# Finding each expert's 64 tokens in two halves of 256 columns and merging the sorted lists

### What does this kernel compute?

```python
def expert_choice_ffn(x, w_router, b_router, w_gate, w_up, w_down):
    cap = EC_FACTOR * s // N_EXPERTS                       # 64
    logits = jnp.einsum('bsd,de->bse', x, w_router) + b_router
    aff = jax.nn.softmax(logits, axis=-1)
    g, idx = lax.top_k(aff.transpose(0, 2, 1), cap)        # per expert, over the tokens
    xs = jax.vmap(lambda xb, ib: xb[ib])(x, idx)
    hg = jnp.einsum('becd,edf->becf', xs, w_gate)
    hu = jnp.einsum('becd,edf->becf', xs, w_up)
    y = jnp.einsum('becf,efd->becd', jax.nn.silu(hg) * hu, w_down)
    y = y * g[..., None]
    # ... scatter-add of y to the chosen tokens
```

### Which lines change?

The softmax's token tiles are laid into columns so that one transpose of 64 columns puts tokens 0 to 255 of the 16 experts on partitions 0 to 15 and tokens 256 to 511 on partitions 32 to 47 (the partitions between hold zeros). The eight rounds then run on 64 partitions and 256 columns and give two sorted lists of 64 for each expert. The greater of entry n of one list and entry 63-n of the other, over all n, are the expert's 64 greatest: six operations make values and indices of it behind two copies.

```diff
@@ -441,11 +441,17 @@
         hr_tok = at("hr_tok", [P, TB, D], 80 * K)
 
         logit_t = at("logit_t", [N_EXP, S], 196 * K)
-        aff_t = at("aff_t", [N_EXP, S], 198 * K)
+        aff_t = at("aff_t", [CAP, S // 2], 198 * K)
         R = 176 * K
-        aff = at("aff", [P, TB, N_EXP], R)
-        top_v = at("top_v", [N_EXP, P], R + 256)
-        top_i = at("top_i", [N_EXP, CAP], R + 768, U32)
+        aff = at("aff", [P, TB, 2 * N_EXP], R)
+        top_v = at("top_v", [N_EXP, P], R + 512)
+        B = 204 * K + 512
+        half_v = at("half_v", [CAP, CAP], B)
+        half_i = at("half_i", [CAP, CAP], B + 256, U32)
+        half_f = at("half_f", [CAP, CAP], B + 512)
+        other_v = at("other_v", [N_EXP, CAP], B + 768)
+        other_f = at("other_f", [N_EXP, CAP], B + 1024)
+        kept = at("kept", [N_EXP, CAP], B + 1280)
         top_f = at("top_f", [N_EXP, P], R + 1024)
         slot_gain = at("slot_gain", [P, N_EXP], R + 1536)
         slot_id = at("slot_id", [P, N_EXP], R + 1600)
@@ -961,7 +967,7 @@
             act.wait_ge(routed, KB)
             act.activation(logit_t[:], bank[3][0:N_EXP, :], ACT.Copy).then_inc(logit_ready, 1)
             act.wait_ge(soft_in, 1)
-            act.activation(aff[:], aff[:], ACT.Exp).then_inc(soft_exp, 1)
+            act.activation(aff[:, :, 0:N_EXP], aff[:, :, 0:N_EXP], ACT.Exp).then_inc(soft_exp, 1)
             def hidden_units(e):
 
                 act.wait_ge(gate_mm, e + 1)
@@ -1255,8 +1261,8 @@
                 last = pe.transpose(bank[1][:, N_EXP * t:N_EXP * t + N_EXP], logit_t[:, P * t:P * t + P], ident[0:N_EXP, 0:N_EXP])
             last.then_inc(logit_tok, 1)
             pe.wait_ge(aff_ready, 1)
-            for t in range(TB):
-                last = pe.transpose(bank[2][0:N_EXP, P * t:P * t + P], aff[:, t, :], ident[:])
+            for b in range(2):
+                last = pe.transpose(bank[2][0:CAP, P * b:P * b + P], aff[:, 2 * b:2 * b + 2, :].rearrange("p a e -> p (a e)"), ident[:])
             last.then_inc(aff_ps, 1)
             pe.wait_ge(top_ready, 2)
             pe.transpose(bank[3][:, 0:N_EXP], top_v[:], ident[0:N_EXP, 0:N_EXP])
@@ -1588,34 +1594,46 @@
 
             scale_h((0, 1))
 
+            link(dve.memset(aff[:], 0.0))
             dve.wait_ge(bias_in, 16)
             dve.wait_ge(logit_tok, 1)
+            real = aff[:, :, 0:N_EXP]
             for t in range(TB):
-                last = dve.scalar_tensor_tensor(aff[:, t, :], bank[1][:, N_EXP * t:N_EXP * t + N_EXP], stat[:, 20 + t:21 + t], route_b[:],
+                last = dve.scalar_tensor_tensor(aff[:, 2 * (t % 2) + t // 2, 0:N_EXP], bank[1][:, N_EXP * t:N_EXP * t + N_EXP], stat[:, 20 + t:21 + t], route_b[:],
                                                 ALU.mult, ALU.add)
             link(last)
-            link(dve.tensor_reduce(row_stat[:, 0, :], aff[:], AX.X, ALU.max))
-            dve.tensor_tensor(aff[:], aff[:], row_stat[:, 0, :].unsqueeze(2).broadcast_to([P, TB, N_EXP]), ALU.subtract).then_inc(soft_in, 1)
+            link(dve.tensor_reduce(row_stat[:, 0, :], real, AX.X, ALU.max))
+            dve.tensor_tensor(real, real, row_stat[:, 0, :].unsqueeze(2).broadcast_to([P, TB, N_EXP]), ALU.subtract).then_inc(soft_in, 1)
             scale_h((2,))
             dve.wait_ge(soft_exp, 1)
-            link(dve.tensor_reduce(row_stat[:, 1, :], aff[:], AX.X, ALU.add))
+            link(dve.tensor_reduce(row_stat[:, 1, :], real, AX.X, ALU.add))
             link(dve.reciprocal(row_stat[:, 2, :], row_stat[:, 1, :]))
-            dve.tensor_tensor(aff[:], aff[:], row_stat[:, 2, :].unsqueeze(2).broadcast_to([P, TB, N_EXP]), ALU.mult).then_inc(aff_ready, 1)
+            dve.tensor_tensor(real, real, row_stat[:, 2, :].unsqueeze(2).broadcast_to([P, TB, N_EXP]), ALU.mult).then_inc(aff_ready, 1)
             scale_h((3,))
             dve.wait_ge(tok_ready, 1)
             dve.wait_ge(aff_ps, 1)
 
             for r in range(CAP // 8):
-                v8, i8 = top_v[:, 8 * r:8 * r + 8], top_i[:, 8 * r:8 * r + 8]
-                left = bank[2][0:N_EXP, :] if r == 0 else aff_t[:]
+                v8, i8 = half_v[:, 8 * r:8 * r + 8], half_i[:, 8 * r:8 * r + 8]
+                left = bank[2][0:CAP, 0:S // 2] if r == 0 else aff_t[:]
                 link(dve.max(v8, left))
                 link(dve.max_index(i8, v8, left))
                 if r < CAP // 8 - 1:
                     link(dve.match_replace(aff_t[:], v8, left, -1.0))
-            for r in range(2):
-                last = dve.tensor_copy(top_f[:, CAP * r:CAP * r + CAP], top_i[:])
-            last.then_inc(top_ready, 1)
-            dve.tensor_copy(top_v[:, CAP:2 * CAP], top_v[:, 0:CAP]).then_inc(top_ready, 1)
+
+
+            def twice(t):
+                return t[0:N_EXP, :].unsqueeze(1).broadcast_to([N_EXP, 2, CAP])
+
+            pairs = "e (a n) -> e a n"
+            dve.tensor_copy(other_v[:], half_v[2 * N_EXP:3 * N_EXP, ::-1])
+            link(dve.tensor_copy(half_f[:], half_i[:]))
+            dve.tensor_tensor(kept[:], half_v[0:N_EXP, :], other_v[:], ALU.is_ge)
+            link(dve.tensor_scalar(other_f[:], half_f[2 * N_EXP:3 * N_EXP, ::-1], float(S // 2), None, ALU.add))
+            dve.tensor_tensor(top_v[:].rearrange(pairs, a=2), twice(half_v), twice(other_v), ALU.max).then_inc(top_ready, 1)
+            link(dve.tensor_tensor(half_f[0:N_EXP, :], half_f[0:N_EXP, :], other_f[:], ALU.subtract))
+            link(dve.tensor_tensor(half_f[0:N_EXP, :], half_f[0:N_EXP, :], kept[:], ALU.mult))
+            dve.tensor_tensor(top_f[:].rearrange(pairs, a=2), twice(half_f), twice(other_f), ALU.add).then_inc(top_ready, 1)
             dve.wait_ge(top_ps, 1)
             for i in range(2):
                 last = dve.tensor_copy(slot_tok[CAP * i:CAP * i + CAP, :], bank[3][CAP * i:CAP * i + CAP, N_EXP + i:2 * N_EXP:2])
```

### What does the profiler show before the change?

How to read it: one execution, slowest core, us unless ns; L and a number is a source line. 1 busy time by engine, 2 the same in 40 slices (tenths; PEclk the granted TensorE clock), 3 DMA queues, 4 the chain that set the end, 5 groups by cost and what they waited for, 6 DMA issues and landing times.

```text
span 1091.0 us, 12551 instructions
## 1 busy us (share of the span) xinstructions
PE 965.8 (89%) x4995; PEld 590.7 (54%) x4995; DVE 443.3 (41%) x757; ACT 312.5 (29%) x573; POOL 36.1 (3%) x30
## 2 busy tenths in 40 slices
PE   5899999987999999999998199999997999888884
PEld 4788776855677888888775033333332333323221
DVE  3631577676673324344522703232332232323224
ACT  4722556544664332334333001010100010100004
POOL 0180000000000000000000000000000000000000
PEclk9999999988999999999999599999998999999998
DMA  9422110213100632232296699999999999999992
GB/s 283 146 85 89 52 65 20 63 39 116 39 2 2 162 111 98 96 102 91 79 420 273 231 369 426 428 381 432 425 431 427 429 427 428 427 429 429 427 424 90
DMA packets 55461, 258.88 MB, mean 237 GB/s; under 512 B 4317, under 2 KB 33402, under 8 KB 42746
## 3 DMA queue, kind: packets, MB, share of 16 engines
q1 hardware_dynamic: 53978, 253.56, 58.9%
q0 software_dynamic: 1152, 4.19, 1.1%
q10 hardware_dynamic: 288, 0.53, 0.2%
HBM read 254.08 MB, written 4.19 MB: 237 GB/s over the span
## 4 chain that ended last, share of the span: by engine, by line
PE 68%; DMA 16%; DVE 8%; ACT 4%; issue 3%; SPq 1%; ACTq 0%; DVEq 0%; POOLq 0%
PE bank L1301 13%; PE bank L1024 10%; PE bank L1026 10%; PE bank L1025 10%; DMA gu_w<-in_w_up 8%; PE bank L1326 8%; DMA gu_w<-in_w_gate 3%; DMA down_w<-in_w_down 3%; PE bank L1282 2%; PE bank L1067 2%; PE bank L1101 2%; PE bank L1058 2%; PE bank L1154 1%; PE bank L1156 1%; PE bank L1155 1%
## 5 line engine op out<-in xcount | busy, mean ns | idle before, releaser
L1301 PE MATMUL bank<-gu_w,xs_t 128*64 128x512 f32 x1024 | 232.6, 600 | 16.4 <-DMA gu_w<-in_w_gate 15.3
L1301 PEld LDWEIGHTS bank<-gu_w,xs_t 128*64 128x64 f32 x1024 | 70.8, 138 | 161.1 <-issue 137.4
L1385 DVE TENSOR_TENSOR w_lo<-w_raw,w_hi 128x2048 fp32r<-128x2048 f32 (+4 forms) x71 | 97.4, 1372 | 143.0 <-ACT w_hi L784 142.9
L1024 PE MATMUL bank<-nt_hi,w_hi 128*128 128x512 f32 x336 | 135.5, 403 | 3.6 <-DVE nt_lo L1545 1.9
L1026 PE MATMUL bank<-nt_hi,w_lo 128*128 128x512 f32 x336 | 131.2, 390 | 0.0
L1025 PE MATMUL bank<-nt_lo,w_hi 128*128 128x512 f32 x336 | 131.0, 390 | 0.0
L1326 PE MATMUL bank<-down_w,hidden_t 128*64 128x512 f32 x480 | 112.4, 619 | 13.5 <-DMA down_w<-in_w_down 7.5
L1639 DVE TENSOR_TENSOR h_tok<-bank,h_tok 128x512 f32<-128x512 f32 x120 | 74.4, 681 | 25.8 <-PE bank L1282 25.8
L784 ACT ACTIVATE w_hi<-w_raw 128x2048 fp32r<-128x2048 f32 (+4 forms) x71 | 80.5, 1137 | 10.5 <-PE bank L1156 7.4
L1326 PEld LDWEIGHTS bank<-down_w,hidden_t 128*64 128x64 f32 x480 | 34.3, 142 | 80.9 <-issue 66.0
L1024 PEld LDWEIGHTS bank<-nt_hi,w_hi 128*128 128x128 f32 x336 | 63.1, 188 | 21.8 <-issue 9.2
(11 more groups left out here) (257 smaller groups left out, 1349.9 us busy)
## 6 DMA issues: line engine op xcount, KB each, us to landing
gu_w<-in_w_gate SPq DMA_DIRECT2D x32, 2048.0 KB, 26.9
gu_w<-in_w_up SPq DMA_DIRECT2D x32, 2048.0 KB, 32.5
down_w<-in_w_down SPq DMA_DIRECT2D x30, 2048.0 KB, 19.7
w_raw<-in_w_in SPq DMA_DIRECT2D x22, 1024.0 KB, 5.0
w_raw<-in_w_mem_kv SPq DMA_DIRECT2D x4, 1024.0 KB, 10.2
w_raw<-in_w_out SPq DMA_DIRECT2D x4, 1024.0 KB, 4.9
last_down<-in_w_down_last SPq DMA_DIRECT2D x4, 1024.0 KB, 23.9
x_tok<-in_x SPq DMA_DIRECT2D x4, 512.0 KB, 11.9
```

What stands on the lines that cost most here:

```text
L1024: pe.matmul(ps, l_hi, r_hi, start=(k == 0), stop=False)
L1301: last = pe.matmul(bank[m][CAP * hf:CAP * hf + CAP, :], xs_t[:, 4 * c + k, rows], gu_w[i][2 * m + c][:, k, HALF * hf:HALF * hf + HALF], st ...
L1385: dve.tensor_tensor(w_lo[j % 2][:, part], w_raw[j % 2][:, part], w_hi[j % 2][:, part].bitcast(F32), ALU.subtract).then_inc(w_lo_ready, end ...
```

### How fast was the old version?

| | us |
|---|---|
| median of 3 runs | 1096.83 |
| the profiled execution, its own time | 1092.84 |
| its span in the trace | 1091.0 |
| TensorE busy | 965.8 (89%) |
| VectorE busy | 443.3 (41%) |
| ScalarE busy | 312.5 (29%) |
| search, first MAX8 to last FIND_INDEX8 | 600.60 to 618.04 |
| first gather issued | 620.12 |
| first gate matmul | 626.64 |

### What was expected?

The prediction took the VectorE search as the only work on the chain, with a DMA-bound weight stream behind it that moves with it. Sum: 6.1 + 0.2 - 1.2 = 5.1 us, so 1096.8 - 5.1 = 1091.7 us, range 1089.8 to 1094.8.

### Faster or slower?

Faster: a run takes 0.52% less time than it did.

The kernel with the change takes 1091.32 us (median of 9 runs, 1086.48 to 1092.92) against 1096.52 us of the kernel before (median of 9 runs, 1090.69 to 1100.29). The ratio is 0.9948 with a 95% interval of 0.9924 to 0.9972: faster by 0.5%, 5.2 us by the medians, and by between 3 and 8 us at the interval's ends.

What follows compares the result with a forecast made beforehand.

Steps and rivals of the forecast that it cites:

- everything loaded ahead has landed before the search ends: Weight loads issued ahead of the search: all landed before it ends; the next load is issued only at 630.86 us.
- Search, 6.1 us saved at 0.27 us an instruction: Top-64 search on VectorE: 256 columns instead of 512 save about 0.27 us on each of 23 instructions, 6.1 us.
- a 64-column cast for 140 ns: VectorE timing: with 690 ns for a 512-column operation, it gave roughly 1.2 ns a column and about 60 ns fixed.
- still less a column and more fixed: Search instructions on VectorE: as a longer form they may cost under 1.2 ns a column and over 60 ns fixed.
- More partitions cost nothing: Search on VectorE: using more partitions than the 16 before should add no time.
- Transposes, 0.2 us saved: Affinities ahead of the search: two transposes in place of four save 0.2 us.
- Merge, 1.2 us added: Behind the search: eight operations merging the lists take 1.6 us to the transpose, where 0.44 us lay before; 1.2 us more.
- The memset costs nothing: Memset of the affinities: it falls into VectorE's wait for the logits and adds no time.
- An earlier search moves the weight stream and the end by as much: Expert stage: the weight stream waits for the first expert's matmuls to use a buffer, so the whole gain reaches the end.
- The prediction's sum of 5.1 us: Whole kernel: 6.1 us from the search plus 0.2 from transposes less 1.2 for the merge, all on the chain.

### Why was the prediction right?

The predicted time was 1091.7 us, between 1089.8 and 1094.8; 1091.32 us were measured, at a ratio of 0.9948 (0.9924 to 0.9972) to the kernel before. The main cause of the gain is the shorter search: its 23 instructions (8 MAX8, 8 FIND_INDEX8, 7 MATCH_REPLACE8) take 420, 410 and 400 ns on 256 columns instead of 682, 674 and 664 ns on 512, and the search 11.42 us instead of 17.47. One step did not hold, that everything loaded ahead has landed before the search ends; for this change it cost nothing.

Below, stages and ends are counted from the softmax's first operation on VectorE, since its start lies between 595.6 and 603.4 us over the profiled executions for reasons ahead of the change. "The first load" is the first 2 MB weight load that waits until the expert matmuls have used a buffer; the weight stream runs from it to the end. Point by point:

- **Search, 6.1 us saved at 0.27 us an instruction.** Measured 6.05 us at 0.262 to 0.264. The prediction took a 64-column cast for 140 ns, but the 0.28 us of its row hold two casts that overlap; each takes 175 to 183 ns. By 179 ns and the 690 ns of a 512-column operation it would have been 1.14 ns a column and about 106 ns fixed instead of 1.2 and 60. The prediction allowed for still less a column and more fixed, and that is what the search shows: with 128 columns MAX8 took 286 ns, which makes 1.02 to 1.05 ns a column and about 155 ns fixed. The fixed part is why halving the columns takes off 38% of the instruction and not 50%. The Trainium skill, "VectorE: DVE Perf Modes", section on the TRN2 errata, gives (N+151)/0.96 ns for an fp32 tensor_tensor. An estimate by this formula for the three lengths is 691, 424 and 291 ns; the traces' MAX8 rows lie 1 to 2% below it.
- **More partitions cost nothing.** The line through 286 and 420 ns, both on 64 partitions, leads to 688 ns at 512 columns, and 682 ns were measured there on 16 partitions. Only the value loads rose, from 79 to 83 ns, 0.06 us over 15 of them.
- **Transposes, 0.2 us saved.** 0.20 us measured, with 64 columns in two transposes instead of 16 in four.
- **Merge, 1.2 us added.** Mis-sized: 1.44 us. Its eight operations take 1.88 us to the transpose, where 1.6 were estimated: they start 0.19 to 0.25 us after one another, and the transpose starts 0.33 us after the last. With the merge left out, this stretch fell to 0.48 us, but of the 1.40 us only 0.44 reached the end: the gather met the last of the loads issued ahead and took 0.52 us longer, and 0.54 us went to TensorE's clock, on which more below.
- **The memset costs nothing.** It ran at 599.56 us, and VectorE still waited 0.49 us for the logits behind it.
- **An earlier search moves the weight stream and the end by as much.** This was the step that mattered most. The stream itself is moved as a whole: from the first load to the end it is 460.14 us before and 460.11 after. With the search run twice, 11.43 us longer, the kernel took 1103.03 us (1.0077 of the kernel before, 1.0049 to 1.0105), and the end moved 11.71 us. Ahead of the first load the step holds less exactly: the first gate matmul came 4.90 us earlier and the first load 4.30, for the reason given below.
- **Everything loaded ahead has landed before the search ends.** This step failed. It was read from the kernel before, where the last of these loads lands at about 615.1 us while its search runs to 618. In the kernel after the search ends at 614.65 us, from 612 to 616 the engines still move 418 GB/s, and the last load lands at about 617.5. It cost nothing only because the gather is issued later still, at 618.15, and takes 4.36 us against 4.47 before. Cut the search further and the collision is there: with one round of eight left, the gather was issued 10.43 us earlier, took 10.94 us, and the end came only 4.52 us earlier (the kernel took 1088.56 us, 0.9928 of the kernel before). With the last two weight loads put behind that gather it took 4.45 us again. In the 10.94 us the gather was slowed and not held back to the end: from 609 to 613 us its packets took 23 to 25% of the DMA engines' time and the loads' 72 to 73%. The Trainium skill, "DMA: Bandwidth & Descriptors", section on queues, rings and completion order, says that a DMA engine goes round between the queue rows that have work, a packet at a time; these shares agree with it.

What the prediction left out is TensorE's clock. From the first gate matmul to the first load it took 4.82 us instead of 4.22, which took back 0.6 us. Busy time by 1 us stretches, the kernel before and then the kernel after (third number from the end: granted clock):

```profile
626.00:627.00 1.00, 0.97 (x5) 0.51 (x5) 0.94 (x2) 0.00 (x0) 0.11 (x1) 0.50 0.00 0
627.00:628.00 1.00, 1.00 (x4) 0.23 (x2) 0.34 (x1) 0.00 (x0) 0.82 (x1) 0.63 0.00 0
628.00:629.00 1.00, 1.00 (x8) 0.35 (x6) 0.00 (x0) 0.00 (x0) 0.00 (x0) 1.00 0.58 86
```

```profile
624.00:625.00 1.00, 0.97 (x5) 0.43 (x5) 0.94 (x2) 0.00 (x0) 0.19 (x1) 0.50 0.00 0
625.00:626.00 1.00, 1.00 (x4) 0.24 (x2) 0.27 (x1) 0.00 (x0) 0.75 (x1) 0.50 0.00 0
626.00:627.00 1.00, 1.00 (x4) 0.24 (x2) 0.00 (x0) 0.00 (x0) 0.00 (x0) 0.56 0.65 82
627.00:628.00 1.00, 1.00 (x8) 0.38 (x6) 0.00 (x0) 0.00 (x0) 0.00 (x0) 1.00 0.76 299
```

TensorE had been nearly idle for the whole search, and the granted clock is 0.50 (1.2 GHz) when the gate matmuls begin, at 626.64 and 624.57 us. The 0.63 and 0.56 of the stretches in which it rises put its return to 1.00 (2.4 GHz) at 1.1 us after that in the kernel before and 2.3 us after it in the kernel after. That is 1.2 us more at half the clock, or 0.6 us of matmul time, which is the whole difference. Five more kernels, each the kernel after with the search or what follows it changed, bear it out, in one execution each:

| kernel | clock back at 1.00, us after the first gate matmul | first gate matmul to the first load, us | the second less half of the first |
|---|---|---|---|
| before | 1.1 | 4.22 | 3.7 |
| search on 128 columns | 1.5 | 4.42 | 3.7 |
| one search round of eight, last two loads behind the gather | 2.2 | 4.76 | 3.7 |
| after | 2.3 | 4.82 | 3.7 |
| one search round of eight | 2.8 | 5.05 | 3.7 |
| merge left out | 3.4 | 5.36 | 3.7 |
| search run twice | 4.1 | 5.73 | 3.7 |

Why the clock comes back sooner or later is not shown. The longest search has the latest return, but the kernel before, with the second longest, has the soonest, so the 0.6 us are not shown to belong to the change.

By the stages, then, the traces show 4.33 us of gain, in one execution of each kernel, within the measured interval of 3 to 8 us. The prediction's sum of 5.1 us is 0.8 us larger: 0.24 us are the merge and 0.6 the clock; the other terms are each within 0.1 us. That the medians' 5.2 us lie nearer to 5.1 is in part luck, since the stage ahead of the router scatters by more than that; how much of the difference between 4.33 and 5.2 us is this scatter was not resolved. The gain of 0.52% also lies so close to half a per cent that the side on which it fell was open beforehand: the prediction gave 0.40 to "faster by over 0.5%" and 0.56 to "within 0.5%".

### What carries over to other kernels?

Split a serial search over idle partitions: an instruction's time falls with the columns only, down to its fixed part. So the next halving gained half of the last one's (3.06 us after 6.05, measured in a kernel that simply left half of the tokens out), while one merge costs 1.4 us; the merge of four lists that such a kernel would need was not built. When a stream of loads saturates the DMA engines but starts on a compute event, the end moves with that event: 11.7 us later for 11.4 us of added search, 4.3 us earlier for a first gate matmul 4.9 us earlier. Ask also what will be in flight when a small dependent transfer comes earlier: here every further microsecond off the search is partly given back by a slower gather (1.0 of 2.8 us with the search on 128 columns, 6.6 of 10.4 us with one round of eight). Putting the last two loads behind the gather removed that and brought the first gate matmul 6.4 us forward, but only 2.6 us of it reached the end, as the stream behind the gather was longer. And an engine that idled through the stretch that is shortened may start at its lower clock: TensorE ran its first 1.1 to 4.1 us of gate matmuls at 1.2 GHz.

### What did the runs show of the hardware?

MAX8, FIND_INDEX8 and MATCH_REPLACE8 on 512, 256 and 128 columns of f32 took 682, 420, 286 ns; 674, 410, 277 ns; and 664, 400, 268 ns, on 16 partitions in the first case and 64 in the others, with a value load of 79 to 83 ns in front of the latter two. An indirect gather of 128 rows (0.5 MB) took 4.3 to 4.5 us from issue to landing when no weight load was under way, 4.88 and 5.36 us when the last load landed 0.6 and 1.8 us after its issue, and 10.94 us when the engines moved 430 GB/s for most of it. TensorE's granted clock was 0.50 at the first gate matmul of all seven kernels, behind a search in which it had been nearly idle, and was back at 1.00 from 1.1 to 4.1 us later.
